# Causal attentions with the bias added on VectorE and dense work between heads; experts with the large token stream first

## The diff under test

In the two attentions of the first block the products that added bias and mask in PSUM are gone. One VectorE instruction reads the scores from PSUM, adds bias or mask, writes the sum to SBUF and takes the row maximum; ScalarE's exponential reads that. The flipped identity is gone too: the bias is written to DRAM once for each of 128 partitions (`rev_rows`, 2.6 MB) and read from there with the row order turned. The projections of the latents are issued between the heads of attention A, those of the gates between the heads of attention M; queries are rotated tile by tile, and the gates' sigmoid is taken afterwards in SBUF. In layer 0 the indices of stream x are made and handed to the gather before those of stream c; both transposed affinities are copied out of PSUM before the selection of x starts; and the expert loop issues the gate and up products of x before those of c. The diff, cut to its core:

```diff
-    attn("A", HA, TC, 1, TC)
-    for t in range(3):
-        r.add(("cq", t)); b.add(("cq", t), 2); side("cq", t)
-    r.add(("ckv", 0)); b.add(("ckv", 0), 2); side("ckv", 0)
-    b.add("nq")
+    def causal(tag, fill):
+
+        b.add((tag, "S", 0), TC)
+        for h in range(HA):
+            if h + 1 < HA:
+                b.add((tag, "S", h + 1), TC)
+            fill(h)
+            b.add((tag, "T", h), TC)
+            b.add((tag, "O", h))
+
+    def latents(h):
+
+        if h < 6 and h % 2 == 0:
+            r.add(("cq", h // 2)); b.add(("cq", h // 2))
+        elif h < 6:
+            b.at[(("cq", h // 2), 1)] = b.next_step(); side("cq", h // 2)
+        elif h == 6:
+            r.add(("ckv", 0)); b.add(("ckv", 0), 2); side("ckv", 0)
+        else:
+            b.add("nkv"); b.add("nq")
+
+    def gates(h):
+
+        if h % 2 == 0:
+            r.add(("ga", h // 2)); r.add(("gb", h // 2))
+        b.at[("ga", h)] = b.next_step()
+        b.at[("gb", h)] = b.next_step()
+
+    causal("A", latents)
     r.add(("kr", 0)); b.add(("kr", 0)); side("kr", 0)
-    b.add("nqb")
-    b.add("nkv")
-    b.add("krr")
-    b.add("nkvb")
+    b.add("nkvb"); b.add("nqb"); b.add("krr")
+    r.add(("ukv", 0)); b.add("kn", HM); b.add("vm", TC); side("ukv", 0)
     for t in range(4):
         r.add(("uq", t)); b.add(("uq", t), 2); side("uq", t)
-    b.add("qr", HM)
-    r.add(("ukv", 0)); b.add("kn", HM); b.add("vm", TC); side("ukv", 0)
-    attn("M", HM, TC, 1, TC)
+        for h in range(2 * t - 2, 2 * t):
+            if t:
+                b.at[("qr", h)] = b.next_step()
+    for h in (6, 7):
+        b.at[("qr", h)] = b.next_step()
+    causal("M", gates)
     for half in range(2):
         r.add(("upa", half)); r.add(("upb", half))
-        for t in (2 * half, 2 * half + 1):
-            r.add(("ga", t)); r.add(("gb", t))
-            b.add(("merge", t), 8)
+        for c in range(4 * half, 4 * half + 4):
+            b.at[("ya", c)] = b.next_step()
+            b.at[("yb", c)] = b.next_step()
...
-            b.add((i, "idx"))
+            for j, s in enumerate(sets):
+                b.add((i, "idx"), 1)
+                b.at[((i, "idx"), s)] = b.at.pop(((i, "idx"), 0))
...
-                for m, s in (("G", "x"), ("G", "c"), ("U", "x"), ("U", "c"), ("T", "x"), ("XT", "x"), ("T", "c"),
+                for m, s in (("G", "x"), ("U", "x"), ("G", "c"), ("U", "c"), ("T", "x"), ("XT", "x"), ("T", "c"),
...
+            pool.dma_start(rev_rows, bass.AP(rev_dram.tensor, 0, [[RL, HA], [0, P], [1, RL]])).then_inc(S["rev_stored"], 16)
+            pool.wait_ge(S["rev_stored"], 32)
             for h in range(HA):
                 if h >= 2:
-                    pool.wait_ge(S["smax_ready"], TC * (h - 1))
-                src = bass.AP(rev_dram.tensor, h * RL, [[1, P], [1, 512]])
+                    pool.wait_ge(*me.read(("A", "S", h - 2), TC - 1))
+                src = bass.AP(rev_rows.tensor, h * P * RL + P - 1, [[RL - 1, P], [1, 512]])
...
-            attn("A", HA, TC, T, TC, P1, PT1, True, 1.0)
-            norm((T, 6, lambda c: CQ[:, c, :], lambda c: SQ6[:, c, :], "nq", None, None,
-                  lambda c: me.read(("cq", c // 2), c % 2)))
-            norm((T, 2, lambda c: CKV[:, c, :], lambda c: SQ6[:, c, :], "nkv", None, None,
-                  lambda c: me.read(("ckv", 0), c)))
+            def causal(tag, fill):
+
+                def exps(h):
+                    act.wait_ge(*me.next("smax_ready"))
+                    for qi in range(TC):
+                        row = P1[:, TC * (h % 2) + qi, 0:P * (qi + 1)]
+                        act.activation(row, row, ACT.Exp, bias=stat[:, 0, h % 2, qi:qi + 1], scale=1.0,
+                                       accum_out=stat[:, 1, h % 2, qi:qi + 1]).then_inc(S["exp_ready"], 1)
+
+                exps(0)
+                for h in range(HA):
+                    if h + 1 < HA:
+                        exps(h + 1)
+                    fill(h)
+                    for kc in range(TC):
+                        act.wait_ge(*me.full((tag, "T", h), kc))
+                        b = me.bank((tag, "T", h), kc)
+                        act.activation(PT1[:, kc, P * kc:T], b[:, P * kc:T], ACT.Copy).then_inc(
+                            me.freed((tag, "T", h), kc), 1)
+
+            def latents(h):
+
+                if h == HA - 1:
+                    squares(2, lambda c: CKV[:, c, :], lambda c: SQ8[:, c, :], lambda c: me.read(("ckv", 0), c))
+                    squares(6, lambda c: CQ[:, c, :], lambda c: SQ8[:, 2 + c, :], lambda c: me.read(("cq", c // 2), c % 2))
+
+            causal("A", latents)
+            root("nkv", T, 2, rs_kv)
+            root("nq", T, 6)
...
+                for stage, gate in (("ga", GA), ("gb", GB)):
+                    act.wait_ge(*me.read(stage, c))
+                    act.activation(gate[:, c, :], gate[:, c, :], ACT.Sigmoid).then_inc(S["gate_ready"], 1)
...
+            def causal(tag, bias, fill, dst):
+
+                def rows(h):
+                    for qi in range(TC):
+                        n = P * (qi + 1)
+                        dve.wait_ge(*me.full((tag, "S", h), qi))
+                        b = me.bank((tag, "S", h), qi)
+                        v.tensor_tensor_reduce(P1[:, TC * (h % 2) + qi, 0:n], b[:, 0:n], bias(h)[:, 512 - n:512], 1.0, -3e38,
+                                               ALU.add, ALU.max, stat[:, 3, h % 2, qi:qi + 1]).then_inc(
+                            me.freed((tag, "S", h), qi), 1)
+                    for qi in range(TC):
+                        dve.wait_ge(*me.read((tag, "S", h), qi))
+                    v.tensor_scalar(stat[:, 0, h % 2, :], stat[:, 3, h % 2, :], -1.0, None, ALU.mult).then_inc(
+                        S["smax_ready"], 1)
+
+                def divide(h):
+                    dve.wait_ge(*me.next("exp_ready", TC))
+                    v.reciprocal(stat[:, 2, h % 2, :], stat[:, 1, h % 2, :]).then_inc(me.stepped(), 1)
+                    dve.wait_ge(*me.steps())
+                    for qi in range(TC):
+                        row = P1[:, TC * (h % 2) + qi, 0:P * (qi + 1)]
+                        v.tensor_scalar(row, row, stat[:, 2, h % 2, qi:qi + 1], None, ALU.mult).then_inc(S["p_ready"], 1)
+
+                rows(0)
+                divide(0)
+                for h in range(HA):
+                    if h + 1 < HA:
+                        rows(h + 1)
+                        divide(h + 1)
+                    fill(h)
+                    dve.wait_ge(*me.full((tag, "O", h)))
+                    b = me.bank((tag, "O", h))
+                    p = slice(h % 2 * 64, h % 2 * 64 + 64)
+                    v.tensor_copy(dst[p, h // 2, :], b[p, :]).then_inc(me.freed((tag, "O", h)), 1)
+
+            def head_bias(h):
+
+                dve.wait_ge(S[f"bias_loaded{h % 2}"], 16 * (h // 2 + 1))
+                return MB[:, h % 2, :]
+
+            def latents(h):
+
+                for stage, j, dst in ([(("cq", h // 2), h % 2, CQ[:, h, :])] if h < 6 else
+                                      [(("ckv", 0), j, CKV[:, j, :]) for j in range(2)] if h == 6 else []):
+                    dve.wait_ge(*me.full(stage, j))
+                    b = me.bank(stage, j)
+                    v.tensor_copy(dst, b[:, :]).then_inc(me.freed(stage, j), 1)
+                if h < 6 and h % 2:
+                    side("cq", h // 2)
+                if h == 6:
+                    side("ckv", 0)
+
+            causal("A", head_bias, latents, OA)
...
-            for t in range(4):
-                side("uq", t)
-            for h in range(HM):
-                rotate(slice(0, QK), QM[0:QK, h, :], QM[0:QK, h, :], "qr", h, T, "q_ready")
...
+                side("uq", t)
+                for h in (2 * t, 2 * t + 1):
+                    rotate(slice(0, QK), QM[0:QK, h, :], QM[0:QK, h, :], "qr", h, T, "q_ready")
...
+            dve.wait_ge(S["mask_loaded"], 16)
+            causal("M", lambda h: MASK[:, 0, :], gates, OB)
+            for c in range(DC):
+                for stage, gate in (("ya", GA), ("yb", GB)):
+                    dve.wait_ge(*me.next("gate_ready"))
+                    dve.wait_ge(*me.full(stage, c))
+                    b = me.bank(stage, c)
+                    v.tensor_tensor(gate[:, c, :], b[:, :], gate[:, c, :], ALU.mult).then_inc(me.freed(stage, c), 1)
+                dve.wait_ge(*me.read("ya", c))
+                dve.wait_ge(*me.read("yb", c))
+                v.tensor_tensor(MERGED[:, c, :], GA[:, c, :], GB[:, c, :], ALU.add).then_inc(S["merged"], 1)
...
+                        if j == 0:
+                            for j2, s2 in enumerate(sets):
+                                a2, n2 = SET[s2]["at"], SET[s2]["tok"]
+                                dve.wait_ge(*me.full((i, "aT"), j2))
+                                b = me.bank((i, "aT"), j2)
+                                v.tensor_copy(AT[:, a2:a2 + n2], b[0:NE, 0:n2]).then_inc(me.freed((i, "aT"), j2), 1)
...
```

(190 more changed lines are left out.)

145 lines of the change are left out of this document (38 added, 107 removed).

## The computation

```python
def _hybrid_mixer(h, positions, ...):
    proj = h @ w_in
    a_qkv, c_q, c_kv, k_r, gate_a, gate_b = jnp.split(proj, IN_SPLIT_POINTS, axis=-1)
    y_a = _dilated_attention(a_qkv, rel_bias) @ w_up_a
    y_b = _mla(c_q, c_kv, k_r, positions, g_q_lora, w_uq, g_kv_lora, w_ukv) @ w_up_b
    merged = jax.nn.sigmoid(gate_a) * y_a + jax.nn.sigmoid(gate_b) * y_b
    return merged @ w_o

def _mla(...):
    q = jnp.einsum('bsl,lhd->bshd', _rmsnorm(c_q, g_q_lora), w_uq)
    kv = jnp.einsum('bsl,lhd->bshd', _rmsnorm(c_kv, g_kv_lora), w_ukv)
    ...
    s = (q_nope @ k_nope + _rope(q_rope) @ _rope(k_r)) * scale
    s = jnp.where(kpos[None, :] <= qpos[:, None], s, NEG_INF)
    p = jax.nn.softmax(s, axis=-1)
    ...

def expert_choice_ffn(h, w_router, w_gate, w_up, w_down):
    cap = EC_CAPACITY_FACTOR * n // N_EXPERTS       # 64 of 512 tokens of x, 32 of 256 of ctx
    aff = jax.nn.softmax(jnp.einsum('bnd,de->bne', h, w_router), axis=-1)
    g, idx = lax.top_k(aff.transpose(0, 2, 1), cap)
    xs = jax.vmap(lambda hb, ib: hb[ib])(h, idx)
    a = jnp.einsum('becd,edf->becf', xs, w_gate)
    u = jnp.einsum('becd,edf->becf', xs, w_up)
    y = jnp.einsum('becf,efd->becd', jax.nn.silu(a) * u, w_down) * g[..., None]
    return jax.vmap(lambda yb, ib: jnp.zeros((n, D)).at[ib.reshape(-1)].add(yb.reshape(-1, D)))(y, idx)
```

## Where the time went without the edit

| | before |
|---|---|
| time, median of 3 (lowest to highest) | 2888.89 us (2886.48 to 2889.21) |
| time of the profiled execution | 2883.19 us |
| span of its trace | 2881.4 us |
| TensorE matmul busy | 2703.9 us, 94% |
| VectorE busy | 878.4 us, 30% |
| ScalarE busy | 458.9 us, 16% |
| 130 to 220 us (attention A, latent projections begin), TensorE busy | 83.29 of 90 us, granted clock 1.00 |
| 300 to 390 us (projections end, attention M begins), TensorE busy | 76.58 of 90 us, granted clock 0.94 |
| 1400 to 1520 us (routing of layer 0), TensorE busy | 87.19 of 120 us, granted clock 0.88 |
| 1520 to 2050 us (expert loop of layer 0), TensorE busy | 528.74 of 530 us, DMA 387 GB/s |

### One profiled run, no edit

The page is one execution under the profiler, slowest core; times in us unless marked ns, Lnnn a source line. Parts: engine busy times, 40 slices in busy tenths (PEclk is TensorE's granted clock), DMA queues, the critical chain, the costliest instruction groups (busy, mean ns, idle before and its releaser), DMA issues.

```text
span 2881.4 us, 30740 instructions
## 1 busy us (share of the span) xinstructions
PE 2703.9 (94%) x12700; PEld 1270.0 (44%) x12700; DVE 878.4 (30%) x1649; ACT 458.9 (16%) x958; POOL 107.4 (4%) x109
## 2 busy tenths in 40 slices
PE   7999889999999999999969999999799979999999
PEld 3544354444444445665533444444456533333333
DVE  5534441038874102246150000000124442222222
ACT  2121130001010002115131111111121321111110
POOL 1000000000000000000001111111000000000000
PEclk9999999999999999999989999999999989999999
DMA  8503302044665421110047999999711037999996
GB/s 319 194 22 126 128 1 97 32 161 174 238 230 219 161 85 48 51 48 26 30 161 300 397 396 393 399 401 399 248 59 59 15 131 319 416 415 410 417 415 258
DMA packets 155853, 604.78 MB, mean 210 GB/s; under 512 B 12080, under 2 KB 80304, under 8 KB 97344
## 3 DMA queue, kind: packets, MB, share of 16 engines
q1 hardware_dynamic: 144624, 574.52, 51.1%
q0 software_dynamic: 9696, 25.33, 3.1%
q10 hardware_dynamic: 1456, 3.86, 0.4%
HBM read 592.12 MB, written 14.70 MB: 211 GB/s over the span
## 4 chain that ended last, share of the span: by engine, by line
PE 70%; issue 15%; DMA 8%; DVE 5%; ACT 2%; SPq 0%; POOL 0%; DVEq 0%; POOLq 0%; ACTq 0%
PE ps L1683 69%; DMA expert_sums_x<-W 6%; DMA ring<-in_w_in 2%; ACT W L846 1%; DVE stat L1255 1%; DVE W L1656 0%; ACT W L859 0%; PE ps L2277 0%; PE ps L1689 0%; DVE stat L1253 0%; DMA h_rows_c<-W 0%; PE ps L2234 0%; DVE XC L1373 0%; PE ps L1815 0%; DVE prods L1099 0%
## 5 line engine op out<-in xcount | busy, mean ns | idle before, releaser
L1683 PE MATMUL ps<-HT,ring 128*128 128x512 f32 (+1 forms) x2128 | 860.4, 565 | 14.0 <-DMA ring<-in_w_in 6.6
L1683 PE MATMUL ps<-W 128*64 128x512 f32 (+7 forms) x3000 | 607.8, 503 | 37.6 <-ACT W L859 22.2
L1683 PEld LDWEIGHTS ps<-HT,ring 128*128 128x128 f32 x2128 | 405.3, 191 | 458.9 <-issue 443.1
L1683 PE MATMUL ps<-ring,W 128*64 128x512 f32 (+3 forms) x3168 | 471.9, 492 | 5.0 <-issue 2.7
L1683 PEld LDWEIGHTS ps<-W 128*64 128x64 f32 (+4 forms) x3000 | 241.2, 138 | 355.3 <-issue 322.2
L1683 PE MATMUL ps<-W,ring 128*128 128x512 f32 (+2 forms) x736 | 325.3, 601 | 10.4 <-DMA ring<-in_w_in 5.5
L1683 PEld LDWEIGHTS ps<-ring,W 128*64 128x64 f32 (+2 forms) x3168 | 171.5, 126 | 284.5 <-issue 255.6
L1099 DVE CUSTOM_DVE_ANT_0 prods<-ring,cond,pcol 128x1024 f32<-128x1024 f32 x208 | 266.8, 1283 | 35.2 <-DMA ring<-in_w_ada_first 15.7
L1683 PEld LDWEIGHTS ps<-W,ring 128*128 128x128 f32 (+2 forms) x736 | 137.4, 187 | 194.7 <-issue 191.6
L1373 DVE SCALAR_TENSOR_TENSOR XC<-ps,mod,XC 128x512 f32<-128x512 f32 (+1 forms) x128 | 90.6, 717 | 355.3 <-PE ps L1683 321.8
L1566 DVE TENSOR_TENSOR W<-ps,W 128x512 f32<-128x512 f32 (+1 forms) x32 | 17.9, 558 | 521.6 <-PE ps L1683 521.6
(11 more groups left out here) (209 smaller groups left out, 1401.0 us busy)
## 6 DMA issues: line engine op xcount, KB each, us to landing
ring<-in_w_gate SPq DMA_DIRECT2D x139, 1024.0 KB, 10.1
ring<-in_w_up SPq DMA_DIRECT2D x75, 1024.0 KB, 8.5
W<-in_w_up SPq DMA_DIRECT2D x64, 1024.0 KB
W<-in_w_down SPq DMA_DIRECT2D x64, 1024.0 KB, 8.1
HT<-in_w_down SPq DMA_DIRECT2D x64, 1024.0 KB, 11.0
ring<-in_ada_w SPq DMA_DIRECT2D x48, 1024.0 KB, 7.4
ring<-in_w_in SPq DMA_DIRECT2D x30, 1024.0 KB, 7.7
ring<-in_w_ada_rest SPq DMA_DIRECT2D x16, 1024.0 KB, 6.4
```

The lines of the kernel that those rows point to most:

```text
L1683: ins = nc.tensor.matmul(o, l, r, start=start, stop=stop)
```

## Expected

TensorE was taken to bound attention A and the expert loop, with VectorE having time to spare. Savings of 23 + 4 + 7 + 5.5 + 2 + 3 + 5, about 50 us, gave 2839 us, range 2826 to 2856.

## Measured

The edit saved 2.9% of the run time.

The changed kernel takes 2805.26 us (median of 4, 2802.91 to 2806.55) against 2887.79 us before: a ratio of 0.9713, 95% interval 0.9696 to 0.9730, so 82.5 us less. The profiled execution took 2805.18 us, its span is 2803.2 us, 78.2 us less than before.

What follows compares the result with a forecast made beforehand.

Steps and rivals of the forecast that it cites:

- The products' price: Attentions A and M: removing bias products saves 23 us, faster score products some 4 us, removing mask products 7 us.
- The waits and the clock: First block: 3 us gained for smaller waits and for the clock of 0.94 in the stage at M's start.
- the wait for a gate tile: Gate projections: TensorE's 5.5 us wait for a gate tile goes, since M now hides its load.
- The start of M: Start of attention M: the 8.3 us wait mostly stays behind the last query rotations and a side tile; 2 us gained.
- The late bias: Attention A: 2.6 MB more DMA traffic could make the bias late, costing only some 5 us once; not in the sum.
- The routing: Before the expert loop: affinities copied early let the last store of rows land before the first gather; 5 us gained.
- The expert loop: Loop stays bound by TensorE; tiles are released later but expected to land before use; no gain in the sum.
- rival in which later released tiles bring waits for weights: Expert loop: weight waits of 4 us on each of 16 experts give about 2903 us; any slower outcome had chance 0.03.

## Afterwards

### Why the prediction was wrong

**Main cause of the outcome.** The first block gives 66.8 of the 78.2 us by which the trace is shorter. About 45 of them are in the heads of the two attentions (A, the one with the bias, and M, the one with the mask), where two parts of the change work together: the bias and mask products taken off TensorE are worth 34 us (3.33 us in each head of A, 0.90 us in each head of M, measured by putting them back), and dense projections between the heads hide the trip through VectorE and ScalarE. Some 21 us more come from the new order of the other projections. With the addition on VectorE but the dense work behind the heads, TensorE waited 2.75 us in each head of A and 2.9 in M, its granted clock fell to 0.84 of full speed, the heads became 27 us slower than before, and the whole kernel took 2876.3 us. The dense work also hides waits that stood in the kernel before: with the products put back and the dense work kept, the waits for ScalarE's copies stayed away and the kernel took 2855.7 us, although the bias, which reaches SBUF late in both kernels, cost this one about 13 us more at A's start.

How far the cover is needed depends on ScalarE's order. In the changed kernel four exponentials of the next head, 2.3 us, stand ahead of the copies of the transposed rows, and without dense work TensorE waits for them. Whether taking the copies first would do in place of the dense work was not run.

**The products' price: right.** Forecast were 23 us for the bias products, 4 us because A's scores would run faster without bias products between them, and 7 us for the mask: 34 us. Measured were 8 x 3.33 = 26.6 and 8 x 0.90 = 7.2 us.

**The waits and the clock: this step failed, and most of the miss is here.** The prediction's sum allowed 3 us for "smaller waits" and for a clock below full speed. The runs and traces show some 29 us of waits and lower clock in its place: about 13 in the heads, 8.3 in the projections ahead of M, and 7.2 above forecast behind M. The trace of before had 14 waits of TensorE for ScalarE's copies of the transposed rows, 14.7 us together, and the sum left them out, and gave no reason. The waits were avoidable: ScalarE took the next head's last exponential, 0.7 us long and itself late, ahead of those copies. Moving that one exponential behind the copies in the kernel before removed all 14 waits and 11.7 us. In the changed kernel the exponentials are over long before the transposes, and beyond the products a head takes another 0.96 us less in A and 0.97 in M (10.39 - 3.33 - 6.10 and 7.77 - 0.90 - 5.90), over 14 heads about 13 us.

The same term was all that the sum had for the stretches around the attentions. Between c_kv's projection and the first score of M the gain was 8.3 us: waits of 3.7 and 1.3 us went, and the granted clock there rose from 0.96 to 1.00, which I estimate at 3.5 of 87 us. The stretch is as short when the dense work stands behind the heads (78.8 us) and when the products are back (78.9 us), so the new order of norms, projections and rotations makes it. In the gates, up and out projections the gain was 12.7 us, once the moved gate products (16 x 6.87 us) are set aside, where 5.5 were forecast for the wait for a gate tile. The wait went, and with it a second one of 2.3 us and the lower clock behind both. The forecast gave as reason that M hides the tile's load; but with the gate products behind M's heads again the wait was gone too, so the new order of products and tiles is enough. On the clock: the stretch from that wait to the norm had a granted clock of 0.95 before (155 us), and the whole stretch of 121 us after has 0.98. Timeline of before, at that wait and a little later:

```profile
503.00 6.44 PE L1683 MATMUL ps<-W,ring 128*128 128x512 f32 x8 [5.51 <-DMA ring<-in_w_in]
516.15 3.60 PE L1683 MATMUL ps<-W,ring 128*128 128x512 f32 x8
```

The stretch from there to the norm, before (the number ahead of the last two is the granted clock):

```profile
503.00:658.00 155.00, 146.20 (x392) 65.75 (x392) 36.98 (x56) 12.08 (x19) 0.00 (x0) 0.95 0.31 106
```

And the whole stretch after:

```profile
471.00:592.00 121.00, 114.23 (x329) 52.09 (x328) 46.09 (x69) 14.61 (x26) 3.02 (x5) 0.98 0.35 120
```

Eight instructions took 6.44 us right after the wait and 3.60 us a little later, so the 5.5 us of waiting cost nearly 3 us more. The granted clock was 0.84 in A's heads with waits of 2.75 us in every head, and 1.00 with the dense work between the heads; it is a mean over the clock's two levels, 1.2 and 2.4 GHz. The Trainium skill, page "TensorE: Matmul & The Clock Gate", section "Loop structure matters more than you think", says that a long wait between matmuls lets the clock drop and that a loop nest which keeps them back to back keeps it up. These two traces agree. With waits of 1.1 us per head, before, the granted clock also read 1.00, so not every wait brings the clock down.

**The start of M: about right.** Forecast was that the last rotations on VectorE keep most of 8.3 us of waiting and 2 us go. In the changed kernel TensorE waits 3.1 and 0.8 us there, for those rotations, and the wait of 8.3 us for the first divided rows is gone, since the gate products fill the time that the first exponentials need. The 4.4 us of waiting saved are not all gain: the first 32 dense instructions took 15.5 us instead of 13.9. What is left for M's start is about 3 us (29.7 of the stretch, less 7.2 for the mask, 12.7 behind M and 6.8 for the copies' waits).

**The late bias: named as a risk, not taken off the sum.** The copy of the bias to 128 rows in DRAM took 22.7 us, the first bias reached VectorE at 120.85 us, TensorE waited 3.7 us, and its next 16 dense instructions took 9.98 us instead of 7.1. That is 6.6 us lost once, where the prediction had "some 5 us" as a side risk. It hides a part of the miss: without it the time would lie still further below the range.

**The routing: right in mechanism, low in size.** Forecast were 5 us because the last store of rows would no longer hold up the first gather. The stretch up to the expert loop gained 7.0 us; with the early copy alone in the kernel before, the way from the logits to the loop shortened by 4.5 us, and the rest is argued to be taking stream x first and a little clock. The 8.7 us that the prediction read as the wait for that store are GpSimd's idle time since it issued the store; the indices were written only 4.7 us before the gather started, and no more than those the store could cost.

**The expert loop: this step failed too, to the good.** The forecast was no change, with a rival in which later released tiles bring waits for weights and 2903 us. No such wait came: TensorE has none for weight tiles in the loop. But the loop gained 5.5 us, as an expert takes 33.3 us instead of 33.6. With the old order of products put back (gate of x, gate of c, up of x, up of c) it took 33.6 again and the loop 4.3 us more. The Trainium skill, page "TensorEngine Tiling (Array Packing)", section "Key Properties", says that changing the tiling mode drains TensorE. Two alternations fewer between 64 and 32 stationary columns save 0.29 us per expert here, which would agree in direction; that such an alternation is a change of mode, and that a drain is the cause, no run here shows.

### What to carry to other kernels

Before putting a wait down as a round trip that can't be helped, look at what stood ahead in the queue of the engine that was waited for: one exponential ahead of four copies cost 1.1 us in each of 14 heads. Moving work from the busiest engine to idle ones can lengthen the trip through them: in the heads it lost 27 us without independent work to fill the trip, and gained 45 us with it. Count a wait of several microseconds on TensorE at more than its length: behind the wait of 5.5 us the lower clock took nearly 3 us more. And when a change also reorders work around its main part, run the main part taken back: here some 21 us came from the order alone.

### What the runs showed of the hardware

- Four score products of A (1280 columns) with four bias products between them cost a head 3.33 us more than the scores alone, 2.6 ns for each column added, while the mask's 512 columns in M cost 0.90 us, 1.8 ns per column. A's scores have 64 rows of stationary operand and the bias product has 128; M's have 96 and 128. That the alternation of 64 and 128 rows is the reason for the higher price was not run by itself.
- The instruction that adds, writes and takes the row maximum on VectorE (0.69 us for 512 columns from PSUM) is as long as the row maximum alone (0.69 us); only a read of the accumulator of 0.08 us comes on top. In groups of 16 instructions, first before, then after:

```profile
L1253 DVE TENSOR_REDUCE stat<-ps 128x1 f32<-128x512 f32 x16 | 11.1, 691 | 15.7 <-PE ps L1683 15.6
L1349 DVE CUSTOM_DVE_ANT_0 W<-ps,W 128x512 f32<-128x512 f32 x16 | 11.0, 690 | 3.5 <-PE ps L1777 3.5
```

- With waits of 2.75 us in heads of 10.3 us the granted clock was 0.84; with waits of 1.1 us in heads of 10.4 us it was 1.00.
